# A decoder step on one NeuronCore: the first FFN turn of each token half with eight plain block products

### What does this kernel compute?

```python
def swiglu(h, w_gate, w_up, w_down):
    return (jax.nn.silu(h @ w_gate) * (h @ w_up)) @ w_down

x = x + swiglu(rmsnorm(x, ffn_norm[layer]), w_gate[layer], w_up[layer], w_down[layer])
```

### Which lines change?

In the first turn (turn 0) of each half, gate and up are computed with eight plain block products each (`plain_products`) instead of seven with combinations. Turn 0 then needs neither token sums nor weight combinations: the four token parts themselves are cut (`part_hi`, `part_lo`), and a weight unit is cut whole (`cut_whole`, 2048 wide on ACT and on DVE). All four parts are scaled on DVE; ACT's `gained` and POOL's `scaled` are gone, and so are POOL's combinations for turn 0. The four token sums are made during turn 0 for turn 1: the first and second on DVE, the third and fourth on POOL, and they are cut (`a_hi`, `a_lo`) late in turn 0. POOL's addition of squares stands ahead of other work in its program. PE does one product more in gate and one in up, at each of the four starts.

Core of the diff:

```diff
-            def a_s2(h):
...
+    def token_part(h, b):
+
+        return (tokens_of(aHF[:, 2, :], h), a_sum(h, 6), a_sum(h, 3), tokens_of(aHF[:, 1, :], h))[b]
...
             def third_sum(n, h):
 
-                pool.wait_ge(f_prep, preps(n, h, SUM1[h]))
-                pool.tensor_tensor(a_sum(h, 3), a_11(h), a_sum(h, 3), ALU.subtract).then_inc(pool_made, 1)
+                pool.wait_ge(f_prep, preps(n, h, SUM2))
+                pool.wait_ge(h_lo, parts_before(stat(n, h)) + 4)
+                pool.tensor_tensor(a_sum(h, 3), token_part(h, 0), token_part(h, 2), ALU.subtract).then_inc(f_prep, 1)
...
-                if n == 1:
-                    pool.wait_ge(b_pv, 1)
-                else:
-                    pool.wait_ge(zy_lo, RH + 1)
-                combinations(0, r0, n0, 0)
+                f_squares(n, 1, sq1, acc1)
                 load(0, 0, r0 + 1, old)
-                f_squares(n, 1, sq1, acc1)
-                scaled(n, 1, 0, 1, a_sum(1, 4), rr1)
-                pool.wait_ge(job_done, j0 + 2 * KC + 6)
-                combinations(1, r0, n0, 0)
+                load(0, 1, r0 + 1, old)
                 third_sum(n, 1)
-                pool.wait_ge(job_done, j0 + RO_J)
                 fourth_sum(n, 1)
                 pool.wait_ge(f_prod, at(PRODS, 7, 0, n0))
-                combinations(0, r0 + 1, n0 + 1, 0)
-                load(0, 1, r0 + 1, old)
+                combinations(0, r0 + 1, n0 + 1, 0, True)
                 load(0, 0, r0 + 2, old)
...
+            def plain_turn(n, h, r0, n0):
...
+                part_hi(n, h, 2, n0 - FG)
+                part_hi(n, h, 3, n0 - FG)
+                if not h:
+                    cut_down(2, r0 - 1, 0)
+                    cut_whole(1, r0, 0)
+                for x in (0, 3, 2, 1):
+                    plain_silu(h, n0, 0, x)
+                cut_plain(0, r0 + 1, 0)
+                cut_combined(0, n0 + 1, 0)
+                a_hi(n, h, n0, 0)
+                a_hi(n, h, n0, 1)
...
+            def plain_products(h, r0, n0, u, base, j0):
...
+                for s, (x, b, wb) in enumerate(PLAIN_STEPS):
+                    bank, fresh = PLAIN_BANK[x], s in (0, 1, 4, 5)
...
+                        for kc in range(KH):
+                            mm = pe.matmul(out, w_ops[u][:, wb, a, kc * P:(kc + 1) * P], part_cut(h, b)[lo][:, kc, :],
+                                           start=(fresh and n == 0 and kc == 0), stop=(not fresh and n == 2 and kc == KH - 1), skip_group_check=True)
...
+                plain_products(0, r1, n1, 0, base, j0)
+                downs(1, r1 - 1, n1 - 1, 0, 0, 2)
+                plain_products(0, r1, n1, 1, base, j0)
+                downs(1, r1 - 1, n1 - 1, 0, 1, 2)
...
+            def plain_turn(n, h, r0, n0):
+
+                if not h:
+                    hidden_lo(1, n0 - 1, 0, 11, 1, 1, 1)
+                    hidden_lo(1, n0 - 1, 0, 12, 2, 0, 1)
+                    part_lo(n, h, 1)
+                    scaled(n, h, 2, rr2, n0 - FG)
+                    scaled(n, h, 3, rr2, n0 - FG)
+                    released(dve, n0 - FG, 6)
+                    part_lo(n, h, 2)
+                    part_lo(n, h, 3)
+                    cut_down(2, r0 - 1, 0)
+                    cut_whole(1, r0, 0)
+                    first_sum(n, h)
+                    f_drains(1, n0 - 1, 0, 0, range(KC))
+                second_sum(n, h)
+                cut_plain(0, n0 + 1, 0)
+                cut_combined(0, r0 + 1, 0)
+                a_lo(n, h, 0)
+                a_lo(n, h, 1)
+                plain_gated(h, n0, 0, 0)
+                plain_gated(h, n0, 0, 3)
+                hidden_lo(h, n0, 0, HIDDEN[0], 0, 0, 0)
+                hidden_lo(h, n0, 0, HIDDEN[1], 3, 1, 0)
+                plain_gated(h, n0, 0, 2)
+                plain_gated(h, n0, 0, 1)
+                if not h:
+                    f_drains(1, n0 - 1, 0, 1, range(4))
+                a_lo(n, h, 2)
+                if not h:
+                    f_drains(1, n0 - 1, 0, 1, range(4, KC))
+                a_lo(n, h, 3)
```

More of the change, by code:

```diff
@@ L470, in parts_before @@
     def parts_before(e):
-        return TG * KC + 7 * e if e < 2 else 2 * TG * KC + 7 * e
+        return TG * KC + 8 * e if e < 2 else 2 * TG * KC + 8 * e
     def stat(n, h):
@@ L1700, in downs, with ffn_turn @@
                     passes(ps[:, b, 0:width], wv, [[x_[:, k, g, 0:width] for x_ in (hidH, hidL)] for k in range(2)]).then_inc(f_down, 1)
-            def ffn_turn(h, hp, r0, n0, i, first=False, a_base=None, j0=None, root=None):
-                products(h, r0, n0, i, 0, a_base, j0)
-                if not first:
-                    downs(hp, r0 - 1, n0 - 1, i, 0, 2)
+            def ffn_turn(h, r0, n0, i, second=None, root=None):
+                products(h, r0, n0, i, 0, second)
+                downs(h, r0 - 1, n0 - 1, i, 0, 2)
                 if root:
@@ L1709, in ffn_turn @@
                 products(h, r0, n0, i, 1, root=roots_before(stat(root[0], 0)) + root[1] + 1 if root else None)
-                if not first:
-                    downs(hp, r0 - 1, n0 - 1, i, 1, 2)
+                downs(h, r0 - 1, n0 - 1, i, 1, 2)
             def ffn(n):
@@ L2258, in ffn_turn @@
                 c12(h, n0, i, 0)
-                if not first:
-                    f_drains(hp, n0 - 1, i, 0, range(KC))
-                if not final and not first:
+                f_drains(h, n0 - 1, i, 0, range(KC))
+                if not final and not next_lead:
                     cut_plain(0, n0 + 1, i)
                 middle2(h, n0, i, 1)
-                if first:
-                    cut_plain(0, n0 + 1, i)
+                if next_lead:
+                    cut_whole(0, r0 + 1, i)
                 elif not final:
@@ L2330, in ffn @@
-                for d in range(6, KC):
-                    out_drain(j0, last + d)
-                ffn_turn(1, 1, r0, n0, 0, first=True, lead=n)
-                with dve.Fori(1, KC) as i:
-                    ffn_turn(1, 1, r0, n0, i)
-                for i in range(KC, FG):
-                    ffn_turn(1, 1, r0, n0, i, recip=(n, i - KC) if i < KC + 2 else None, next_lead=n if i == FG - 1 else None)
-                ffn_turn(0, 1, r1, n1, 0, lead=n)
-                with dve.Fori(1, FG - 1) as i:
-                    ffn_turn(0, 0, r1, n1, i)
@@ L2340, in ffn @@
-                ffn_turn(0, 0, r1, n1, FG - 1, final=True)
+                scaled(n, 1, 0, rr1, n0)
+                out_drain(j0, last + 2)
+                scaled(n, 1, 1, rr1, n0)
+                part_lo(n, 1, 0)
+                out_drain(j0, last + 3)
+                reciprocal(n, 1, 1, rr1)
+                part_lo(n, 1, 1)
+                scaled(n, 1, 2, rr1, n0)
+                for d in range(4, 6):
+                    out_drain(j0, last + d)
+                scaled(n, 1, 3, rr1, n0)
@@ new lines, in ffn @@
+                out_drain(j0, last + 6)
+                first_sum(n, 1)
+                out_drain(j0, last + 7)
+                dve.wait_ge(job_done, j0 + RO_J)
+                part_lo(n, 1, 2)
+                part_lo(n, 1, 3)
+                cut_whole(1, r0, 0)
+                plain_turn(n, 1, r0, n0)
+                ffn_turn(1, r0, n0, 1)
+                with dve.Fori(2, KC) as i:
+                    ffn_turn(1, r0, n0, i)
+                for i in range(KC, FG):
+                    ffn_turn(1, r0, n0, i, recip=(n, i - KC) if i < KC + 2 else None, next_lead=n if i == FG - 1 else None)
```

389 lines of the change are left out of this document (194 added, 195 removed).

### What does the profiler show before the change?

The page is one execution under the profiler, slowest core; times in us unless marked ns, Lnnn a source line. Parts: engine busy times, 40 slices in busy tenths (PEclk is TensorE's granted clock), DMA queues, the critical chain, the costliest instruction groups (busy, mean ns, idle before and its releaser), DMA issues.

```text
span 3176.8 us, 59429 instructions
## 1 busy us (share of the span) xinstructions
PE 3013.8 (95%) x22542; PEld 2803.9 (88%) x22542; DVE 2025.4 (64%) x3823; ACT 1225.8 (39%) x2686; POOL 790.8 (25%) x689
## 2 busy tenths in 40 slices
PE   9999999778999899998999999999998999989999
PEld 7877778657999899997898998888888999989999
DVE  6574737558777877777331312366767777887776
ACT  6343436634434433334222131434543443443432
POOL 0000001015444444443000000011114444454441
PEclk9999999879999999999999999999998999999999
DMA  6222256567232232322323222577661332323231
GB/s 231 93 91 100 72 184 194 163 261 271 93 106 93 68 106 94 107 97 76 108 70 112 87 99 95 164 231 236 201 229 35 106 106 93 107 94 105 95 103 67
DMA packets 162495, 400.38 MB, mean 126 GB/s; under 512 B 19793, under 2 KB 72177, under 8 KB 137961
## 3 DMA queue, kind: packets, MB, share of 16 engines
q1 hardware_dynamic: 134984, 200.20, 18.6%
q0 software_dynamic: 27360, 198.19, 18.3%
HBM read 324.37 MB, written 101.76 MB: 134 GB/s over the span
## 4 chain that ended last, share of the span: by engine, by line
PE 80%; DVE 8%; DMA 3%; ACT 2%; issue 2%; SPq 2%; POOL 1%; DVEq 0%; POOLq 0%; ACTq 0%
PE ps L1440 31%; PE ps L1681 25%; PE ps L1462 17%; PE ps L1578 1%; DMA ret_s<-zS 1%; DVE aL L2160 1%; PE ps L1453 1%; DVE aF L2140 1%; DMA chunk<-g_cols 1%; PE ps L1539 1%; PE ps L1826 1%; PE ps L1557 1%; ACT sc L1061 1%; POOL aHF L562 0%; DVE sc L1992 0%
## 5 line engine op out<-in xcount | busy, mean ns | idle before, releaser
L1440 PE MATMUL ps<-hidH,wHL 128*128 128x260 f32 (+1 forms) x2816 | 524.8, 283 | 20.6 <-DVE xT L2233 14.3
L1462 PE MATMUL ps<-wHL,hH 128*128 128x512 f32 x1664 | 524.6, 396 | 4.4 <-DVE qn L1962 2.9
L1440 PEld LDWEIGHTS ps<-hidH,wHL 128*128 128x128 f32 x2816 | 444.2, 190 | 23.6 <-DVE xT L2233 16.6
L1440 PE MATMUL ps<-hidL,wHL 128*128 128x256 f32 (+1 forms) x1408 | 399.9, 284 | 0.0
L1462 PEld LDWEIGHTS ps<-wHL,hH 128*128 128x128 f32 x1664 | 309.7, 188 | 84.4 <-issue 10.9
L1440 PE MATMUL ps<-hH,wHL 128*128 128x344 f32 x1536 | 367.0, 321 | 11.1 <-DVE hL L1879 11.0
L2233 DVE TENSOR_TENSOR xT<-ps,xT 128x260 f32<-128x260 f32 (+1 forms) x704 | 280.0, 421 | 102.4 <-PE ps L1440 99.8
L1681 PE MATMUL ps<-aH,w_gate 128*128 128x260 f32 (+1 forms) x2112 | 302.8, 287 | 27.9 <-ACT aH L1167 14.7
L1462 PE MATMUL ps<-wHL,hL 128*128 128x512 f32 x832 | 328.8, 395 | 0.0
L1873 DVE TENSOR_TENSOR wHL<-raw,wHL 128x2048 fp32r<-128x2048 f32 x55 | 126.2, 2294 | 309.7 <-ACT wHL L962 309.4
L1681 PEld LDWEIGHTS ps<-aH,w_gate 128*128 128x128 f32 x2112 | 277.7, 193 | 29.1 <-ACT aH L1167 15.1
(11 more groups left out here) (265 smaller groups left out, 5845.1 us busy)
## 6 DMA issues: line engine op xcount, KB each, us to landing
raw<-in_w POOLq DMA_DIRECT2D x188, 1024.0 KB, 5.1
qkv_rows<-ot SPq DMA_DIRECT2D x72, 256.0 KB, 2.0
zS<-in_state_in SPq DMA_DIRECT2D x32, 512.0 KB, 4.7
ret_s<-zS SPq DMA_DIRECT2D x32, 512.0 KB, 4.9
kv_s<-in_cache SPq DMA_DIRECT2D x2, 8160.0 KB
qkv<-qkv_rows SPq DMA_DIRECT2D x48, 256.0 KB, 4.2
g_cols<-rw SPq DMA_DIRECT2D x48, 172.0 KB, 2.2
v_rows<-rw SPq DMA_DIRECT2D x32, 256.0 KB, 2.0
```

The costliest lines, as they stand in the source:

```text
L1440: mm = pe.matmul(out, lhs[k][a], rhs[k][b], start=(k == 0 and q == 0), stop=(k == n - 1 and q == 2))
L1462: mm = pe.matmul(ps[:, b, :], x_[:, kc, c0:c0 + P], w_[:, s, kc % 4 * AW:(kc % 4 + 1) * AW], start=(kc == 0 and q == 0), stop=(kc == KC - ...
```

### How fast was the old version?

| | |
|---|---|
| median of three runs | 3179.28 us |
| the profiled execution, its span from first to last instruction, and the rest around it | 3178.44 us, 3176.8 us, 1.64 us |
| mean granted PE clock | 0.979 of full speed |
| PE matmul, weight load | 95%, 88% of the span busy |
| DVE, ACT, POOL | 64%, 39%, 25% |
| DMA | 126 GB/s mean |

### What was expected?

PE, busy 95% of the span, was taken as the bound. Savings of 8.7 + 11.3 + 3.9 + 2.5 = 26.4 us off 3178.4 gave 3152.0, plus 0.8 for the median: 3153 us; forecast 3145 to 3162 (chance 0.62), range 3141 to 3170.

### What happened to the run time?

The edit saved 0.58% of the run time.

The changed kernel takes 3163.49 us (median of 5, 3160.2 to 3165.65) against 3180.44 (5 runs, 3178.93 to 3184.52) for the kernel before on the same chip: ratio 0.9942, 95% interval 0.9928 to 0.9957. By the ratio that is 18.4 us less, between 13.7 and 22.9; forecast were 26.4, and a time of 3153. The profiled execution took 3164.09 us, span 3162.4.

What follows compares the result with a forecast made beforehand.

Steps and rivals of the forecast that it cites:

- The four starts: First, second, third and fourth start, where turns 0 and 1 run: 8.7, 3.9, 11.3 and 2.5 us less.
- Squares: POOL's addition of squares comes earlier: PE still waits 7.6 us at the first start, no longer at the third.
- sums to gate: PE's stretch from the sums of squares to gate: 14.0 us kept at first start, 15.1 becomes 12.3 at third.
- Plain products: Turn 0's eight products: parts ready in time at first and third start, late by 0.4 and 1.5 us elsewhere.
- The fourth rival: Turn 0 still waits 7 to 8 us for its parts: about 3178 us, chance counted within the second rival's 0.18.
- The new waits: PE waits for DVE's chain: bank 0 at first and third start, the fifth block at second and fourth.
- the fifth block: Second `downs` of turn 0, second and fourth start: PE waits 10.3 us for a drain; stretch totals 54.8 us.
- The bank waits: Before turn 1's gate, PE waits for bank 0, 20.0 us after the second sum: 8.4 us at first start.
- The step that failed: Loading turn 1's weights earlier costs nothing, as raw data is asked for some 25 us before use.
- The second rival: DVE stands through two POOL operations, or parts are late: 10 to 28 us given back, 3163 to 3181, chance 0.18.

Runs made afterwards that it cites:

- after_spread: The changed kernel with the DRAM-to-DRAM cache copies cut into 36 pieces, two at a time from the third turn on: 3151.7 us, ratio 0.9903.
- after_late: The changed kernel with the cache copies whole, but put off until PE has done two turns: 3204.4 us, ratio 1.0067.
- before_spread: The kernel before with the cache copies cut into pieces and spread over later turns: 3186.0 us, ratio 1.0015.
- after_comb_first: The changed kernel with POOL's four combinations ahead of the third and fourth token sum, which stay on POOL: 3145.0 us, ratio 0.9886.
- after_order: The changed kernel with DVE's gated products and half-0 drains ahead of the cut of turn 1's combined weights: 3162.6 us, ratio 0.9939.
- best: The changed kernel with token sums on DVE, copies spread, and DVE's gated products and drains ahead of the combined-weights cut: 3156.7 us, ratio 0.9928.
- after_sums_dve: The changed kernel with the third and fourth token sum on DVE instead of POOL: 3137.8 us, ratio 0.9863.

### Why was the prediction right, and where it was not?

- **The four starts** were forecast to give 8.7, 3.9, 11.3 and 2.5, and gave 1.8, 4.2, 13.5 and 2.8: 22.3 of 26.4. The signs, the places of the waits and three of four sizes were right. The median, 3163.5, lies 1.5 us above the stretch of 3145 to 3162 that had most of the chances, and that it is no further off is partly luck: two errors of opposite sign, below, nearly met.
- **Squares**: at the first start PE waits 7.40 (forecast 7.6), at the third not at all, and sums to gate take 12.18 there (forecast 12.3). Shown by the traces.
- **Plain products**: no wait in them at the first and third start, 0.53 and 0.43 at the others (forecast 0.4 and 1.5). The fourth rival, plain turns that still wait for their parts, is out.
- **The new waits**: 10.39 at the fifth block against 10.3, and 54.5 us for the second and fourth start against 54.8. The bank waits were put too long, 8.4 and 9.2 against 5.08 and 7.58: from the end of the second sum to the restart of PE pass 18.7 and 19.7 us, not 20.0, that sum itself was 1.2 us earlier than put, and turn 1's gate then takes 11.5 and 11.9, not 12.8. By itself this would have given 33 us, 6.7 past the forecast.
- **The step that failed**: "An earlier load of weights costs nothing: raw data for turn 1 is asked for some 25 us before its use." That holds for the `gate` weights (asked for at 715.05, combined from 744.11 on). The `up` weights are asked for at 738.31 and POOL wants them at 755.9, 17.6 us later; and beside the copies this load takes 29 us. That term was 10.8 us, not nothing: after_spread gives 8.6 of it back at that start (the rest stays as a longer bank wait and slow clock behind it), and after_late moves it to other turns. The trace of before held the warning: the DMA engines are 0.85 busy in the window of the earlier trace rows. In the kernel before that load was issued so late that its lateness cost POOL only 1.43.
- **The second rival** (DVE stands through two and more POOL operations) is real, but not where it was put. In the change it adds some 2 us to the wait of 8.64 (the late cut of 4.43); in before_spread and after_comb_first it stands in the profile behind the odd results, but no run there shows that it is the whole of them.
- **Not settled**: the starts give 22.3 us, the profiled spans differ by 14.4, the medians by 17 and the ratio by 18.4. The profiled kernel before entered the first start 3.8 us earlier than the profiled kernel after, and 4 us more lie between and behind the starts, 3.4 of them between the second and the third. Over fourteen profiles that entry scatters by 6 us. The three of the kernel before and its variants average 681.6, the eleven others 683.9, so that chance may be enough, but a cost of the change of some 2 us there is not excluded. The stretch from the second to the third start varies by 5.5 us among those three alone (1281.1 to 1286.6).
- **What the change is worth by parts**: the token sums on GpSimd cost 25.7 us: with them on DVE the same kernel is at 3137.8. So the gain comes from the earlier squares and the plain products together; no run has one without the other, and what each is worth is read from the waits alone.

### What carries over to other kernels?

An operation moved to an idle engine takes a place in that engine's program: ask what stands behind it there and how long the moved one itself waits for its input (here 14 us of combinations behind two sums of 2.4). A wait that ends on one operation of a long program is rarely cured by moving that operation up; look for what is due at the same place next (after_order, best). And where a bulk copy runs, count the landing of a load from that stretch, not from the median of the run, compare it with the time from each load's issue to its use, and try the copy in pieces: here that paid in the changed kernel and not in the kernel before.

### What did the runs show of the hardware?

- A load of 1 MB by POOL's queue lands after 5.1 us (the page's median). Beside SP's block of copies the median was 8.6 us in the kernel before, 13.7 in the changed one and 25.5 in after_late, the longest 26.3, 28.8 and 57.3. The Trainium skill, DMA: Bandwidth & Descriptors, section "Queues, rings and completion order", says that a DMA engine goes round the queues that have work, one packet at a time. Equal turns of two queues would let such a load take some twice its 5 us, an estimate; two of the medians are near that, the longest take five to eleven times 5.1, with the DMA engines 0.69 busy while the load of 28.8 was under way and 0.59 from 810.40 to 850.90 in after_late. What holds these up beyond equal turns no run here shows.
- A DVE operation with two SBUF inputs can stand through several POOL operations that follow one another without a gap: 0.41 us became 3.78, 1.22 became 5.23. The 5.27 of the earlier trace rows was of this kind. In other places the two engines alternate, one operation each (a low of 2.28 beside a combination of 2.24, third start of after_sums_dve). The Trainium skill, SBUF — State Buffer, section "Who interferes with whom", has the lock for one instruction; the alternating rows agree, these do not, and what decides between the two was not found.
